# Weight chunks of the feed-forward part, two by one transfer

## The diff under test

The host lays the feed-forward weights out so that two neighbouring chunks are one block of 128 partitions x 16 KB. One transfer brings it into two slots that lie side by side, and signals once, on the semaphore of the first slot. The slots are grouped in eight fixed pairs, so 16 slots take part; two that stood by themselves are left out. A transfer waits until both slots of its pair are free. The last two chunks still come singly, the last one in four pieces, now cut out of a 16 KB row. What the engines compute is unchanged, in the same order.

```diff
+PAIRS = ([(s, s + 1) for s in range(0, N_RING, 2)]
+         + [(KV_SLOT, KV_SLOT + 1), (GLU_SLOT, V_SLOT + 1), (V_SLOT, KT_SLOT)])
+PAIR_END = N_CHUNKS - 2
...
+        if FFN_C <= c < PAIR_END:
+            if c % 2 == 0:
+                pair = min(PAIRS, key=lambda two: max(free_after[s] for s in two))
+                turns[pair[0]] += 1
+                for n, slot in enumerate(pair):
+                    take(c + n, slot, pair[0])
...
+        w_pair = {s: at(f"w_pair{s}", [2 * CHUNK], F32, slot_at[s]) for s in PAIR_SLOTS}
...
+            def load_pair(c, src):
+                free(c)
+                free(c + 1)
+                s = RING_SLOT[c]
+                sp.dma_start(w_pair[s][:, :], src).then_inc(chunk_loaded[s], 16)
...
             for r in range(ROUNDS):
-                for q in range(DQ):
-                    load(gate_chunk(r) + q, w_up[r, q])
-                for q in range(DQ):
-                    load(val_chunk(r) + q, w_up[ROUNDS + r, q])
+                for q in range(0, DQ, 2):
+                    load_pair(gate_chunk(r) + q, w_up[r, q // 2])
+                for q in range(0, DQ, 2):
+                    load_pair(val_chunk(r) + q, w_up[ROUNDS + r, q // 2])
                 if r > 0:
                     if r < ROUNDS - 2:
-                        for n in range(DQ):
-                            load(down_chunk(r - 1) + n, w_down[n, r - 1])
+                        for n in range(0, DQ, 2):
+                            load_pair(down_chunk(r - 1) + n, w_down[n // 2, r - 1])
...
-                pe.wait_ge(chunk_loaded[RING_SLOT[c]], 16 * RING_TURN[c])
+                pe.wait_ge(chunk_loaded[SIGNAL_SLOT[c]], 16 * RING_TURN[c])
```

More of the change, by code:

```diff
@@ L248 @@
 K_SLOT = V_SLOT + 2
+PAIRS = ([(s, s + 1) for s in range(0, N_RING, 2)]
+         + [(KV_SLOT, KV_SLOT + 1), (GLU_SLOT, V_SLOT + 1), (V_SLOT, KT_SLOT)])
+PAIR_END = N_CHUNKS - 2
 def plan_ring():
-    slots, before, turn = [], [], []
+    slots, before, turn, head = [], [], [], []
     free_after = [free for free, _ in plan_slots()]
@@ L257, in plan_ring, with take @@
     first = [True] * len(free_after)
-    for c in range(N_CHUNKS):
-        slot = min((s for s in range(len(free_after)) if c <= last_chunk[s]), key=lambda s: free_after[s])
+    def take(c, slot, signal):
         slots.append(slot)
@@ L263, in plan_ring @@
         free_after[slot] = c
[L265 to L270, removed]
+        head.append(signal)
+        turn.append(turns[signal])
+    for c in range(N_CHUNKS):
+        if FFN_C <= c < PAIR_END:
[4 more added lines that the diff above has]
+                    take(c + n, slot, pair[0])
+        else:
+            slot = min((s for s in range(len(free_after)) if c <= last_chunk[s]), key=lambda s: free_after[s])
+            turns[slot] += c not in PIECED
+            take(c, slot, slot)
+    return slots, before, turn, head
+RING_SLOT, RING_BEFORE, RING_TURN, SIGNAL_SLOT = plan_ring()
 BIAS_FREE = max(c for c in range(MIX_C + 4 * DQ) if RING_SLOT[c] == BIAS_SLOT) + 1
@@ L273 @@
 NEAR_FREE = max(c for c in range(N_CHUNKS) if RING_SLOT[c] == NEAR_SLOT) + 1
+PAIR_SLOTS = tuple(first for first, _ in PAIRS)
 EARLY_FREE = max(c for c in range(MIX_C) if RING_SLOT[c] == EARLY_SLOT) + 1
@@ L276 @@
 ATT_FREE = max(c for c in range(MIX_C) if RING_SLOT[c] == ATT_SLOT) + 1
-G_FIN_FREE = max(c for c in range(N_CHUNKS) if RING_SLOT[c] == K_SLOT) + 1
+G_FIN_FREE = max((c for c in range(N_CHUNKS) if RING_SLOT[c] == K_SLOT), default=OUT_C - 1) + 1
 def pieces_done(c, kk=KQ - 1):
@@ L328, in build, with raw_of @@
         w_low = [at(f"w_low{s}", [CHUNK], F32R, o) for s, o in enumerate(slot_at)]
+        w_pair = {s: at(f"w_pair{s}", [2 * CHUNK], F32, slot_at[s]) for s in PAIR_SLOTS}
+        assert all(slot_at[second] == slot_at[first] + CHUNK * 4 for first, second in PAIRS)
         w_high = at("w_high", [N_HIGH, CHUNK], F32R, r_high)
+        def raw_of(c, kk=None):
+            a, width = (0, CHUNK) if kk is None else (WIDE * kk, WIDE)
+            if FFN_C <= c < PAIR_END:
+                a += CHUNK * (c % 2)
+                return w_pair[SIGNAL_SLOT[c]][:, a:a + width]
+            return w_raw[RING_SLOT[c]][:, a:a + width]
         kv_high = [at(f"kv_high{b}", [KQ, SEQ], F32R, r_kv + b * 16 * KB) for b in range(2)]
@@ L581, in _, with free @@
         def _(sp):
-            def load(c, src):
+            def free(c):
                 s = RING_SLOT[c]
@@ L603, in load @@
                     sp.wait_ge(chunk_used, OUT_C)
+            def load_pair(c, src):
[3 more added lines that the diff above has]
+                sp.dma_start(w_pair[s][:, :], src).then_inc(chunk_loaded[s], 16)
+            def load(c, src):
+                free(c)
+                s = RING_SLOT[c]
                 if c in PIECED:
@@ L646, in _ @@
             for r in range(ROUNDS - 3, ROUNDS):
-                for n in range(DQ):
-                    load(down_chunk(r) + n, w_down[n, r])
+                for n in range(0, DQ, 2):
+                    if down_chunk(r) + n < PAIR_END:
+                        load_pair(down_chunk(r) + n, w_down[n // 2, r])
+                    else:
+                        for j in range(2):
+                            load(down_chunk(r) + n + j, w_down[n // 2, r][:, CHUNK * j:CHUNK * j + CHUNK])
             for n, ready, count in ((2, y_right_ready, 1), (0, y_left_ready, 1), (3, y_right_ready, 2),
@@ L758, in split @@
                 if c not in PIECED:
-                    act.wait_ge(chunk_loaded[s], 16 * RING_TURN[c])
+                    act.wait_ge(chunk_loaded[SIGNAL_SLOT[c]], 16 * RING_TURN[c])
                 if c in HIGH_BEFORE:
@@ L764, in split @@
                 if c not in PIECED:
-                    act.activation(high, w_raw[s][:, :], ACT.Copy).then_inc(high_split, 1)
+                    act.activation(high, raw_of(c), ACT.Copy).then_inc(high_split, 1)
                 else:
@@ L1126, in split @@
                 s = RING_SLOT[c]
-                low, raw, high = w_low[s], w_raw[s], w_high[:, HIGH_AT[c], :].bitcast(F32)
+                low, raw, high = w_low[s], raw_of(c), w_high[:, HIGH_AT[c], :].bitcast(F32)
                 if c not in PIECED:
@@ L1523, in halves @@
             def halves(c, ps, k0, own, first, last):
-                pe.wait_ge(chunk_loaded[RING_SLOT[c]], 16 * RING_TURN[c])
+                pe.wait_ge(chunk_loaded[SIGNAL_SLOT[c]], 16 * RING_TURN[c])
                 for kk in range(KQ):
                     rows = slice(OWN * (kk % 2), OWN * (kk % 2) + OWN)
-                    ins = pe.matmul(ps[rows, :], own[:, k0 + kk, :], w_raw[RING_SLOT[c]][:, block_cols(kk)],
+                    ins = pe.matmul(ps[rows, :], own[:, k0 + kk, :], raw_of(c, kk),
                                     start=first and kk < 2, stop=last and kk >= KQ - 2)
@@ L1830, in chunks, with pairs @@
         return np.ascontiguousarray(cut).reshape(columns // WIDE, rows // (KQ * P), P, CHUNK)
+    def pairs(w, axis):
+        c = chunks(w)
+        c = c if axis == 1 else c.transpose(1, 0, 2, 3)
+        two = c.reshape(c.shape[0], c.shape[1] // 2, 2, P, CHUNK).transpose(0, 1, 3, 2, 4)
+        two = np.ascontiguousarray(two).reshape(c.shape[0], c.shape[1] // 2, P, 2 * CHUNK)
+        return two if axis == 1 else np.ascontiguousarray(two.transpose(1, 0, 2, 3))
     def turned(rows):
@@ L1842 @@
         "w_in_dram": chunks(w_in), "w_attn_o_dram": chunks(w_attn_o), "w_conv_o_dram": chunks(w_conv_o),
-        "w_out_dram": chunks(w_out), "w_up_dram": chunks(w_ffn_up), "w_down_dram": chunks(w_ffn_down),
+        "w_out_dram": chunks(w_out), "w_up_dram": pairs(w_ffn_up, 1), "w_down_dram": pairs(w_ffn_down, 0),
         "cols_dram": cols, "b_in_dram": np.asarray(b_in)[0],
```

## The program it belongs to

```python
h2 = rmsnorm(x, norm_ffn_g[l])
gt, val = jnp.split(h2 @ w_ffn_up[l], 2, axis=-1)       # w_ffn_up: 2048 x 11264
gt = depthwise_conv(gt, ffn_dw_w[l], ffn_dw_b[l])       # 3 taps over the tokens
x = x + (jax.nn.silu(gt) * val) @ w_ffn_down[l]         # w_ffn_down: 5632 x 2048
return rmsnorm(x, norm_final_g)
```

## The kernel as it stood

| what | value |
|---|---|
| time, median of 3 runs | 790.8 us (777.69, 790.8, 804.76) |
| time of the profiled execution | 777.69 us |
| its span on the slowest core | 775.9 us |
| spans of the 8 cores | 773.6 to 775.9 us |
| mean granted TensorE clock of the cores | 0.966 to 0.975 |
| PE busy | 687.5 us, 89% of the span |
| VectorE, ScalarE busy | 461.8 us (60%), 362.4 us (47%) |
| DMA | 248.97 MB, mean 321 GB/s |
| the same from 740 us to the end | 221 GB/s |

### Its profile

The page is one execution under the profiler, slowest core; times in us unless marked ns, Lnnn a source line. Parts: engine busy times, 40 slices in busy tenths (PEclk is TensorE's granted clock), DMA queues, the critical chain, the costliest instruction groups (busy, mean ns, idle before and its releaser), DMA issues.

```text
span 775.9 us, 7637 instructions; the slowest of 8 cores (773.6 to 775.9 us)
## 1 busy us (share of the span) xinstructions
PE 687.5 (89%) x2970; PEld 374.3 (48%) x2970; DVE 461.8 (60%) x488; ACT 362.4 (47%) x434; POOL 47.2 (6%) x46
## 2 busy tenths in 40 slices
PE   4999999798999889989999999996969697867975
PEld 3887866565553346555555344332424333333421
DVE  5785496868799989899976425342332324142402
ACT  6653667578871349866754404323131404043203
POOL 3653200000000000000000000000000000100000
PEclk9999999899999999999999999998989899988999
DMA  8999479999899999999999999999999999999993
GB/s 267 294 335 340 131 215 313 355 344 338 288 313 335 340 339 335 340 339 343 340 342 339 339 343 343 343 338 339 346 338 341 338 344 341 346 324 344 341 343 116
DMA packets 36314, 248.97 MB, mean 321 GB/s; under 512 B 4301, under 2 KB 5135, under 8 KB 6671
## 3 DMA queue, kind: packets, MB, share of 16 engines
q1 hardware_dynamic: 35026, 244.60, 93.0%
q10 hardware_dynamic: 1252, 3.87, 1.9%
HBM read 247.93 MB, written 0.52 MB: 320 GB/s over the span
## 4 chain that ended last, share of the span: by engine, by line
PE 37%; DMA 22%; DVE 20%; issue 14%; ACT 4%; SPq 1%; POOL 1%; POOLq 0%; ACTq 0%; DVEq 0%
DMA w_raw<-w_down_dram 18%; DVE w_low L1130 11%; PE bank L1528 7%; PE bank L1509 6%; PE bank L1511 6%; PE bank L1510 6%; PE bank L1543 3%; PE bank L1544 3%; PE bank L1545 3%; DMA g_fin<-g_final_dram 3%; DVE conv_prod L1219 2%; DVE c_near L1221 2%; ACT w_high L765 2%; SPq L613 1%; DMA kv_x<-xt_all_dram 1%
## 5 line engine op out<-in xcount | busy, mean ns | idle before, releaser
L1130 DVE TENSOR_TENSOR w_low<-w_raw,w_high 128x2048 fp32r<-128x2048 f32 x130 | 295.1, 2286 | 142.2 <-ACT w_high L765 141.3
L765 ACT ACTIVATE w_high<-w_raw 128x2048 fp32r<-128x2048 f32 x130 | 246.6, 1911 | 143.6 <-DMA w_raw<-w_up_dram 92.7
L1509 PE MATMUL bank<-w_high,h_high 128*66 128x512 f32 x176 | 75.7, 430 | 35.3 <-DVE w_low L1130 35.3
L1528 PE MATMUL bank<-w_raw,f_u 128*64 128x512 f32 x344 | 81.9, 601 | 17.6 <-DMA w_raw<-w_down_dram 17.5
L1509 PE MATMUL bank<-w_high,loc_high 128*66 128x512 f32 (+1 forms) x192 | 78.9, 411 | 10.4 <-DVE w_low L1130 10.4
L1528 PE MATMUL bank<-w_raw,h_plain 128*64 128x512 f32 x352 | 80.4, 598 | 0.0
L1510 PE MATMUL bank<-w_low,loc_high 128*66 128x512 f32 (+1 forms) x192 | 76.3, 397 | 0.0
L1511 PE MATMUL bank<-w_high,loc_low 128*66 128x512 f32 (+1 forms) x192 | 76.2, 397 | 0.0
L1510 PE MATMUL bank<-w_low,h_high 128*66 128x512 f32 x176 | 74.4, 423 | 0.0
L1511 PE MATMUL bank<-w_high,h_low 128*66 128x512 f32 x176 | 73.7, 419 | 0.0
L1432 DVE TENSOR_SCALAR f_sum<-f_near,par 128x64 f32<-128x64 f32 x44 | 10.8, 309 | 96.4 <-ACT f_near L1051 96.4
(11 more groups left out here) (191 smaller groups left out, 775.9 us busy)
## 6 DMA issues: line engine op xcount, KB each, us to landing
w_raw<-w_up_dram SPq DMA_DIRECT2D x88, 1024.0 KB, 32.9
w_raw<-w_in_dram SPq DMA_DIRECT2D x63, 1024.0 KB, 13.0
w_raw<-w_down_dram SPq DMA_DIRECT2D x43, 1024.0 KB, 33.0
w_raw<-w_out_dram SPq DMA_DIRECT2D x16, 1024.0 KB, 9.0
w_raw<-w_attn_o_dram SPq DMA_DIRECT2D x8, 1024.0 KB, 14.1
w_raw<-w_conv_o_dram SPq DMA_DIRECT2D x8, 1024.0 KB, 8.1
kv_x<-xt_all_dram SPq DMA_DIRECT2D x3, 1024.0 KB, 12.3
gates<-b_in_dram ACTq DMA_DIRECT2D x2, 528.0 KB
```

The lines of the kernel that those rows point to most:

```text
L765: act.activation(high, w_raw[s][:, :], ACT.Copy).then_inc(high_split, 1)
L1130: dve.tensor_tensor(low[:, :], raw[:, :], high, ALU.subtract).then_inc(low_split, 1)
L1509: pe.matmul(ps, high[:, k0 + kk, :], wh, start=start, stop=False)
L1528: ins = pe.matmul(ps[rows, :], own[:, k0 + kk, :], w_raw[RING_SLOT[c]][:, block_cols(kk)], start=first and kk < 2, stop=last and kk >= KQ - 2)
```

## Measured

The kernel now needs 1.6% more time.

The changed kernel takes 795.79 us (median of 12 runs, 790.76 to 806.16) where the kernel before takes 787.55 us (median of 13, with the three known before). Run against run the ratio is 1.0157 with a 95% interval of [1.0098, 1.0216]: slower, and by more than the measurement is uncertain. The profiled execution took 792.82 us, its span is 791.0 us, on core 2, as in the profile before (775.9 us). The ratio leaves out the executions in which a die as a whole ran at a lowered clock, while the medians are over all of them; so the two differ a little.

What follows compares the result with a forecast made beforehand. The prediction took the feed-forward weight stream, limited by memory, as the bound: 0 to -4 us for rate, 0 to +3 us for fewer slots and waiting, nothing at the end, about -1 in sum; it forecast 786 us, range 768 to 801.

Steps and rivals of the forecast that it cites:

- The likeliest case: Whole kernel: time within 2% of the kernel before, chance 0.60, against 0.22 faster and 0.18 slower.
- the sum: Whole kernel: the terms for rate, slots and end together, -4 to +3 us, about -1.
- the price of the wait for a neighbour: Start of the feed-forward part: waiting until both slots are free takes another 3.1 us off the 14.7 us lead.
- The price of the two slots: Feed-forward part: 18 usable slots become 16, 2.1 MB or 6.2 us of stream off the 14.7 us lead.
- the end "costs nothing": End of the feed-forward part: the last two chunks keep single transfers, so no cost.
- the stream's rate: Feed-forward weight stream: 16 KB runs and half the transfers give 0 to 1% of rate, 0 to -4 us.
- the memory is the limit: Feed-forward weight stream: memory, not packet count, limits the rate, as engines are always occupied and eight cores read at once.
- The strongest opposite case: Feed-forward weight stream: 16 KB runs lift the rate 5% to about 358 GB/s, 19 us off, near 770 us; no own chance.

## Review

### Why the prediction was wrong

The prediction forecast no change, -4 to +3 us about an unchanged stream. The kernel became slower by 1.57% [0.98%, 2.16%]; the measured 795.79 us lay inside the range of 768 to 801 us, but that range was as wide as the spread of the three known times, so this says little for the reasoning. The likeliest case was a change within 2%; the measured one is probably that, though its interval reaches past 2%. It isn't neutral, however: the direction was missed. The 786 us did not come out of the sum either: about -1 us from the 790.8 us known before gives 789.8.

- **Main cause.** The feed-forward part now opens with pairs of slots that lie side by side in SBUF but come free far apart, since the chunks ahead of it are still dealt out one by one. One pair takes over the slots of chunks 85 and 92 and waits for 92, so the stream may run only 12 chunks ahead of PE there instead of 17. Two pairs ahead of it the stream already stops: the transfer with chunk 100 waits for chunk 87 and is issued 13.6 us later than before, 2.8 us after the one ahead of it has landed. From 340 to 390 us core 2 moves 274 instead of 341 GB/s, 3.4 MB or 9.8 us too little. The part is bound by its stream, and this comes back nearly in full: the last weight landed 9.6 us later (median of the cores), 8.3 us on core 2. What shows the cause: with the slots of only seven chunks ahead of the part dealt out in another order, and pairs, long rows and 16 slots kept, the kernel was 0.41% [0.08%, 0.74%] over the old time instead of 1.57%, with 321 GB/s in that stretch. With the changed kernel's plan of slots kept and every chunk loaded singly, the dip stayed: 301 to 311 GB/s from 340 to 440 us, against 303 to 307 in the changed kernel and 340 or 341 before.
- **The step that failed: the price of the wait for a neighbour.** The prediction took two slots fewer as 6.2 us and the wait for a neighbour as 3.1 us, off a lead of 14.7 us (the time from issue to landing at the start of the part), and had 5.4 us left. The neighbour was priced at one chunk, as if the two slots of a pair came free one after the other. That holds for the second pair, issued 9.2 us later than its first chunk was before, and not for the next three: 13.6, 16.1 and 16.4 us later, where the lead at the first of them had been 13.2 us. The change had the plan of slots in it; working it through for the first sixteen chunks shows a loss of 5 chunks, 15.5 us by estimate, more than the lead. The price of the two slots was nearer: with 16 slots in the kernel before, transfers landed 10.3 us after their issue instead of 14.7, 4.4 us less where 6.2 had been allowed, and the time stayed, ratio 1.0003 [0.9990, 1.0016].
- **The second step that failed: the end "costs nothing".** It looked at the last two chunks, which still come singly. The ones ahead of them land by twos 6.5 us apart; PE works 3.65 us and idles up to 3.0 us, and on core 2 its clock fell to half (granted clock 0.50 from 769.6 to 779 us), where the eight matmuls of a chunk took 3.68 us instead of 1.94. The time from the last landing to the end went from 9.6 us to a median of 11.9 us and to 16.4 us on the slowest core. With the last twelve chunks loaded singly it was 9.0 to 9.7 us on all cores, and beside the other order of slots these single transfers took 0.57% off the time.
- **What held: the stream's rate.** 0 to 1% was allowed for rows of 16 KB, and the full stream shows hardly any: 7007 packets instead of 14007 moved 340 GB/s as before, and from 440 to 740 us the cores of the changed kernel move 341 to 343 GB/s, those of the kernel before 340 to 341. The one kernel with a lower rate there, 338 or 339 GB/s, had the new layout and single transfers of half a row. That the memory is the limit, as the prediction took it, was not tested. The strongest opposite case, 5% more rate, has no sign in any run. In the Trainium skill, "HBM Reference", section "Specifications (TRN2)", a core's share with its neighbour streaming too is about 358 GB/s; every kernel here levels off 4 to 6% below it, at 338 to 343 GB/s, whatever the length of the row.
- **Do the two causes make up all of it?** With the other order and the single tail together the kernel took the old time, ratio 0.9984 [0.9964, 1.0004], with 60 long transfers left in it. So nothing that is left to the long transfers can be measured. The parts: with the last twelve chunks single in both, the other order took the ratio from 1.0107 [1.0083, 1.0131] to 0.9984, 1.23%, though beside kernels before on two different chips; with the other order in both, the single end took it from 1.0041 to 0.9984, 0.57%, on one chip. Together that is 1.8%, where the change cost 1.57% [0.98%, 2.16%]: the two causes suffice, and a small third one is neither needed nor excluded. What waiting for both slots of a pair at once adds wasn't timed by itself; the rates from 340 to 440 us, nearly the same with and without it, say that it is little.

### What to carry to other kernels

When slots are grouped, work out for every transfer how many chunks back the latest chunk lies that it waits for, above all where the old way of dealing slots meets the new one. How many chunks the smallest of these numbers lies below its old value, times the time of a chunk, against the lead of the stream in that stretch (its time from issue to landing), tells whether it runs dry: 5 x 3.1 us against 13.2 to 14.7 us here. In a part bound by its stream the dryness is paid at the end (9.8 us of it, 8.3 us later on core 2), even if PE is 98% busy when it happens. And keep the last transfers of a stream small, so that little work is left when the last one lands.

### What was not expected of the hardware

Two cores of a neighbouring pair ended apart: in the profile before the spans of the cores lay between 773.6 and 775.9 us, in the one after between 781.1 and 791.0 us, and the even core was the later one each time (786.8 and 781.1, 791.0 and 785.7, 789.0 and 784.5, 786.7 and 782.2 us). That is one execution; in others of the changed kernel the odd core is the later one of some pairs (one has 789.3 and 784.7, but also 784.5 and 788.2 us), and other executions of the kernel before spread nearly as far, from 771.0 to 779.5 us in one. The kernel before with 16 slots shows a spread of the same size (769.1 to 778.9 us) at an unchanged time, and so does the one with the other order and the single tail (775.1 to 784.9 us). So the spread isn't tied to the long transfers, and no run here tells where it comes from.

A stretch in which the stream had been dry is followed by slices well over the steady rate: 437, 459 and 513 GB/s over 1.5 us, where 341 is the mean of a full stretch. All cores have their dip between 340 and 390 us (269 to 281 GB/s). If the slices are read as they stand, a single core's DMA engines are not what holds the rate at 341; no run here has one core streaming alone.
